# Rotary halves added in two wide operations and laid out by ScalarE, with the GLA levels half a unit later

### What is the reference?

```python
def rotary(x, pos):
    half = HEAD_DIM // 2
    ...
    x1, x2 = x[..., :half], x[..., half:]
    return jnp.concatenate([x1 * cos - x2 * sin, x1 * sin + x2 * cos], axis=-1)

def gla_chunk(S, q, k, v, log_f):
    b = jnp.cumsum(log_f, axis=1)
    ...
    w = jnp.where(mask, jnp.exp(jnp.where(mask, diff, 0.0)), 0.0)   # diff = b_t - b_s, t >= s
    scores = jnp.sum(q[:, :, None] * k[:, None, :] * w, axis=-1)
    intra = jnp.einsum('btsh,bshv->bthv', scores, v)
    inter = jnp.einsum('bthd,bhdv->bthv', q * jnp.exp(b), S)
    b_last = b[:, -1]
    S_new = (jnp.exp(b_last)[..., None] * S
             + jnp.einsum('bshd,bshv->bhdv', k * jnp.exp(b_last[:, None] - b), v))
    return S_new, intra + inter

def project(...):
    qa = rotary(heads(qa), pos)          # retention queries, 4 heads of 64
    ka = rotary(heads(ka), pos) * scale  # retention keys
```

### What was edited?

The rotary's subtraction and addition were eight operations of 32 rows on VectorE for the keys and eight for the queries, each writing straight to its place. Now each is one operation of 128 rows into a scratch tile (`r2` and `ssum`), and ScalarE copies the eight 32-row blocks to their places, four for each pair of heads, as a stage `apart`. In the slot tables the six levels, the two GLA transposes and the GLA state update move half a unit later; the GLA outputs and all of retention's stages stay where they are. A new semaphore, `rot_sum`, says that the sums are ready; `rot_ready` is now signalled by ScalarE.

```diff
     (5, 0): [("diag", GLA)],
-    (5, 1): [("level", 0)], (6, 0): [("level", 1)], (6, 1): [("level", 2)],
-    (7, 0): [("level", 3)], (7, 1): [("level", 4)], (8, 0): [("level", 5)],
-    (8, 1): [("tok", GLA, "v")], (9, 0): [("tok", GLA, "k")], (9, 1): [("kv", GLA)],
+    (6, 0): [("level", 0)], (6, 1): [("level", 1)], (7, 0): [("level", 2)],
+    (7, 1): [("level", 3)], (8, 0): [("level", 4)], (8, 1): [("level", 5)],
+    (9, 0): [("tok", GLA, "v")], (9, 1): [("tok", GLA, "k")], (10, 0): [("kv", GLA)],
     (10, 1): [("out", GLA)], (11, 0): [("out_s", GLA)],
     (11, 1): [("diag", RET)],
...
-ROTARY = {(8, 0): (RK, 0), (8, 1): (RK, 1), (10, 0): (RQ, 0), (10, 1): (RQ, 1)}
+ROTARY = {(8, 0): RK, (10, 0): RQ}
+for _slot, _first, _g in (((8, 1), RK, 0), ((9, 0), RK, 1), ((10, 1), RQ, 0), ((11, 0), RQ, 1)):
+    ACT_STEPS[_slot] = ACT_STEPS.get(_slot, []) + [("apart", _first, _g)]
...
+                        elif what == "apart":
+                            _, first, g = st
+                            dst, c = rk if first == RK else rq, slice(g * T, (g + 1) * T)
+                            if layer and first == RK:
+                                for s in range(2):
+                                    act.wait_ge(sems[f"stored{s}"], nth(f"stored{s}", 0))
+                            act.wait_ge(sems["rot_sum"], nth("rot_sum", 1 + (first == RQ)))
+                            for p in range(2):
+                                s32 = slice(32 * (2 * g + p), 32 * (2 * g + p) + 32)
+                                nc.scalar.activation(dst[64 * p:64 * p + 32, c], r2[s32, :], ACT.Copy)
+                                ins = nc.scalar.activation(dst[64 * p + 32:64 * p + 64, c], ssum[s32, :], ACT.Copy)
+                            ins.then_inc(sems["rot_ready"], 1)
...
                         if n == RQ:
-                            dve.wait_ge(sems["rot_ready"], nth("rot_ready", 2))
+                            dve.wait_ge(sems["rot_sum"], nth("rot_sum", 1))
...
-                    def rotary(first, g):
-
-                        dst = rk if first == RK else rq
-                        if layer and first == RK and g == 0:
-                            for s in range(2):
-                                dve.wait_ge(sems[f"stored{s}"], nth(f"stored{s}", 0))
+                    def rotary(first):
+
                         dve.wait_ge(sems["unit_read"], nth("unit_read", first + 2))
-                        c = slice(g * T, (g + 1) * T)
-                        for p in range(2):
-                            s32 = slice(32 * (2 * g + p), 32 * (2 * g + p) + 32)
-                            nc.vector.tensor_tensor(dst[64 * p:64 * p + 32, c], rot[0][s32, :], sq[0][s32, :], ALU.subtract)
-                            ins = nc.vector.tensor_tensor(dst[64 * p + 32:64 * p + 64, c], rot[1][s32, :],
-                                                          sq[1][s32, :], ALU.add)
-                        ins.then_inc(sems["rot_ready"], 1)
+                        if first == RQ:
+                            dve.wait_ge(sems["rot_ready"], nth("rot_ready", 2))
+                        nc.vector.tensor_tensor(r2[:, :], rot[0][:, :], sq[0][:, :], ALU.subtract)
+                        nc.vector.tensor_tensor(ssum[:, :], rot[1][:, :], sq[1][:, :], ALU.add) \
+                            .then_inc(sems["rot_sum"], 1)
```

More of the change, by code:

```diff
@@ L100 @@
     pe_out_s=2, outs_act=2, outs_dve=4, centred=2, gn_var=2, gn_act=6, gn_done=4, pe_back=2, back_read=4,
-    rot_ready=4, ret_scaled=2, o_cleared=1, s_cleared=1, part_hi=8, part_lo=8, pe_heads=4, heads_act=4,
+    rot_sum=2, rot_ready=4, ret_scaled=2, o_cleared=1, s_cleared=1, part_hi=8, part_lo=8, pe_heads=4, heads_act=4,
     pe_score=8, score_dve=32, max_ready=8, exp_done=8, norm_done=8, pe_score_s=4, score_s_dve=8, exp_s=4,
@@ L268, in hybrid_encoder @@
             "pe_out_s", "outs_act", "outs_dve", "centred", "gn_var", "gn_act", "gn_done",
-            "pe_back", "back_read", "rot_ready", "ret_scaled", "o_cleared", "s_cleared",
+            "pe_back", "back_read", "rot_sum", "rot_ready", "ret_scaled", "o_cleared", "s_cleared",
             "part_hi", "part_lo", "pe_heads", "heads_act", "pe_score", "score_dve", "max_ready", "exp_done", "norm_done",
@@ L1158, in _ @@
                         if (n, half) in ROTARY:
-                            rotary(*ROTARY[(n, half)])
+                            rotary(ROTARY[(n, half)])
                         if half == 0 and n > GATE + 1:
```

### Where does the old version spend its time?

How to read it: one execution, slowest core, us unless ns; L and a number is a source line. 1 busy time by engine, 2 the same in 40 slices (tenths; PEclk the granted TensorE clock), 3 DMA queues, 4 the chain that set the end, 5 groups by cost and what they waited for, 6 DMA issues and landing times. The chain is left out here.

```text
span 1419.0 us, 28637 instructions
## 1 busy us (share of the span) xinstructions
PE 1386.3 (98%) x12590; PEld 1344.8 (95%) x12590; DVE 776.7 (55%) x1224; ACT 521.3 (37%) x859; POOL 147.1 (10%) x107
## 2 busy tenths in 40 slices
PE   8999999999999999999999999999999999999996
PEld 8899898899999999999998998989999999999996
DVE  6897767745434334344768967675453343433433
ACT  5333556633223223123433345565331231322331
POOL 0200000031110110200202000001301102002012
PEclk9999999999999999999999999999999999999997
DMA  6113333222222222222221224422222222222211
GB/s 230 61 65 100 95 118 95 78 102 90 88 81 87 89 90 90 90 90 89 77 75 46 67 88 132 134 74 77 88 90 90 90 90 90 85 82 88 89 61 63
DMA packets 50635, 127.82 MB, mean 90 GB/s; under 512 B 8400, under 2 KB 17744, under 8 KB 50512
## 3 DMA queue, kind: packets, MB, share of 16 engines
q1 hardware_dynamic: 50224, 125.44, 26.7%
q10 hardware_dynamic: 288, 0.55, 0.1%
HBM read 118.77 MB, written 7.21 MB: 89 GB/s over the span
## 5 line engine op out<-in xcount | busy, mean ns | idle before, releaser
L1302 PE MATMUL PS<-xhi,whi 128*128 128x272 f32 x1920 | 565.0, 294 | 4.0 <-DVE wlo L767 3.1
L1302 PE MATMUL PS<-xhi,wlo 128*128 128x272 f32 x1920 | 557.2, 290 | 0.0
L1302 PE MATMUL PS<-xlo,whi 128*128 128x272 f32 x1920 | 554.8, 289 | 0.0
L767 DVE TENSOR_TENSOR wlo<-raw,whi 128x1024 fp32r<-128x1024 f32 x200 | 252.9, 1264 | 386.1 <-ACT whi L467 385.3
L467 ACT ACTIVATE whi<-raw 128x1024 fp32r<-128x1024 f32 x200 | 211.5, 1059 | 548.4 <-PE PS L1302 543.9
L1302 PEld LDWEIGHTS PS<-xhi,whi 128*128 128x128 f32 x1920 | 363.2, 189 | 15.5 <-issue 9.7
L1302 PE MATMUL PS<-zhi,wlo 128*128 128x272 f32 x1280 | 371.0, 290 | 0.0
L1302 PE MATMUL PS<-zhi,whi 128*128 128x272 f32 x1280 | 368.8, 288 | 0.4 <-DVE wlo L767 0.4
L1302 PE MATMUL PS<-zlo,whi 128*128 128x272 f32 x1280 | 368.7, 288 | 0.0
L1302 PEld LDWEIGHTS PS<-xlo,whi 128*128 128x128 f32 x1920 | 363.8, 189 | 0.2
L1302 PEld LDWEIGHTS PS<-xhi,wlo 128*128 128x128 f32 x1920 | 363.3, 189 | 0.0
(11 more groups left out here) (226 smaller groups left out, 1050.3 us busy)
## 6 DMA issues: line engine op xcount, KB each, us to landing
raw<-in_wu SPq DMA_DIRECT2D x199, 512.0 KB, 3.4
Bh<-in_bias SPq DMA_DIRECT2D x16, 256.0 KB, 4.1
h<-in_x SPq DMA_DIRECT2D x8, 272.0 KB, 6.1
out_k_t<-att_k SPq DMA_DIRECT2D x8, 272.0 KB, 4.4
out_y_t<-y SPq DMA_DIRECT2D x8, 272.0 KB, 2.7
kct<-in_ck SPq DMA_DIRECT2D x8, 256.0 KB, 3.1
cvb<-in_cv SPq DMA_DIRECT2D x8, 256.0 KB, 4.7
out_v_p<-vtk SPq DMA_DIRECT2D x8, 256.0 KB, 2.2
```

The costliest lines, as they stand in the source:

```text
L767: nc.vector.tensor_tensor(wlo[n % SPL][:, :], raw[n % RAW][:, :], f32(whi[n % SPL][:, :]), ALU.subtract).then_inc(sems["w_lo"], 1)
L1302: return nc.tensor.matmul(out, lhsT, rhs, start=start, stop=stop, skip_group_check=True)
```

### What were the times without the change?

| | |
|---|---|
| median of three runs | 1419.89 us (1417.8 to 1420.12) |
| the profiled execution's own time | 1420.84 us |
| its span in the trace | 1419.0 us |
| mean granted TensorE clock | 0.991 |
| TensorE busy | 1386.3 us, 98% of the span |
| VectorE busy | 776.7 us, 55% |
| ScalarE busy | 521.3 us, 37% |
| GpSimd busy | 147.1 us, 10% |

### Did it help?

Slower: a run takes 0.57% more time than it did.

| | before | after |
|---|---|---|
| median | 1419.25 us (6 runs, 1417.8 to 1420.12) | 1427.84 us (6 runs, 1425.98 to 1428.4) |
| ratio of the times | | 1.0057, 95% interval 1.0045 to 1.0068 |
| the profiled execution's own time | 1420.84 us | 1425.98 us |
| its span | 1419.0 us | 1423.9 us |
| TensorE busy | 1386.3 us | 1386.6 us |

What follows compares the result with a forecast made beforehand. TensorE was taken as the bound, so only its waits move the time. Per layer -1.8 - 0.6 + 0.8 + 0.4 + 3.4 = +2.2 us, two layers +4.4 on 1419.9: 1424.3 us, between 1417.5 and 1429.

Steps and rivals of the forecast that it cites:

- retention's diagonal products wait for the queries' copies on ScalarE: Retention's diagonal: the last query copies end 3.4 us after TensorE could start, a new wait in each layer.
- the square of the GLA outputs: ScalarE, after VectorE's additions: takes 1.06 us, done at about 6.8 us after the GLA output products start.
- the sample's part: ScalarE, between the query copies: the sample's copy, exchange with VectorE and square, 1.2 us.
- The chain: ScalarE, from GLA outputs to last query copy: ends 13.8 us after the GLA output products start.
- Gain of the half unit: First GLA level and retention's key transposes: waits of 1.8 us and 0.6 us go in each layer.
- Wait of the GLA value transposes: Before the GLA value transposes: 0.6 us wait grows by some 0.8 us, VectorE being shared with the keys' rotary.
- State update against half a unit of products: GLA state chain: 3.15 us no longer fits under 3.0 us of products, some 0.4 us new wait per layer.
- The forecast's way to a faster kernel: Both layers: query copies end about when needed, 1.8 and both 0.6 us return, 1415 us; faster given 0.13.

### Why was the prediction right in direction and mechanism, and short in size?

The change moves retention's rotary from narrow VectorE operations to wide ones plus ScalarE copies, and the GLA levels, transposes and state update half a unit later. TensorE is the bound, 97 to 98% busy, and its waits set the time. The forecast was 1424.3 us (1417.5 to 1429), +4.4 us; measured were 1427.84 us, +8.6 us.

**Main cause: retention's diagonal products wait for the queries' copies on ScalarE, 3.8 us in each layer, and TensorE's clock falls with each wait.** The forecast said that ScalarE would still be copying when TensorE could start, because the eight copies stand behind the GLA outputs in its program, with a weight copy between them, and gave the wait 3.4 us. It is 3.8 us. With the queries' rotary alone put back on VectorE the kernel took 1414.83 us, 13.0 us less, and the wait was gone with no other in its place; with all copies on ScalarE but the levels in their old slots the wait was again 3.8 us and the time 1432.59 us. The forecast took 0.6 us for a copy; in the trace their starts lie 0.67 us apart, which adds 0.5 us over eight copies, while the square of the GLA outputs was done 0.3 us earlier than forecast and the sample's part took 0.1 us more. The chain ended 14.1 us after the start of the GLA output products, where 13.8 was forecast. (The Trainium skill, ScalarE: Activation LUTs, section "What ACT_TABLE_LOAD costs", gives about 186 ns plus 0.833 ns for each column, 639 ns for 544 columns: the 650 ns of one copy agree. It also has back-to-back operations overlap by about 93 ns, which this row of copies doesn't do; two 128x512 reads of PSUM in a row, 1.08 us together, do.)

**Gain of the half unit: right in size.** The half unit was to take away the first GLA level's wait of 1.8 us for VectorE to read the diagonal's scores, and the 0.6 us before retention's key transposes. Both are gone. The 1.8 us were back with the levels in their old slots, so they are the half unit's. The 0.6 us were gone there too, and also with the half unit alone, so they are not the half unit's alone.

**Wait of the GLA value transposes: right in size.** It was to grow by 0.8 us from 0.6 and is 1.5 us: the wide additions of the keys stand between the last two levels' reads on VectorE. With the narrow operations in that place and the levels in the new slots it was 3.2 us.

**State update against half a unit of products: right, a little small.** 0.4 us of new wait was forecast, because the state's chain of 3.15 us on VectorE is longer than half a unit of products, 3.0 us; 0.6 us was measured. The wait ended with an operation that the forecast left out: the sample frames' state, 0.46 us, stands behind the 3.15 us, and both took 3.54 us together (93.87 to 97.41 us).

**What failed: the sum ended at the waits.** The waits of TensorE in the stretch of the change grew as follows in the two profiled executions, over both layers:

| TensorE waits for | before | after |
|---|---|---|
| the query copies (diagonal of retention) | 0 | 7.6 |
| the last level's read (GLA value transposes) | 1.3 | 3.0 |
| the state (GLA outputs) | 0 | 1.2 |
| the diagonal's read (first level) | 3.7 | 0 |
| the scaled keys (transposes) | 1.1 | 0 |
| level products on VectorE | 1.0 | 0.5 |
| sum | 7.1 | 12.3 |

That is +5.2 us where +4.4 us was forecast. Over the whole program the waits grew by 4.6 us, since some elsewhere were shorter in this execution, above all one for the weights at the start (2.9 and 2.2 us). The 3 to 4 us that are left of the measured 8.6 are no wait: after an idle stretch of 3.8 us TensorE's granted clock was 0.51 from 111 to 118 us, and the big products there started 0.23 us apart in place of 0.13. The forecast had no term for it. With 3.96 us of throwaway products in place of the idle stretch the clock stayed at 1.00 and the kernel took 1423.78 us, 4.1 us less, though the diagonal started no earlier than the copies' end. (The Trainium skill, TensorE: Matmul & The Clock Gate, section "What's actually happening", has an idle array gated down to 1.2 GHz and full speed only after it has been busy again; the trace agrees, with 0.50 behind the wait.)

The two profiled executions don't show this difference: both have a granted clock of 0.991 over the whole span, and their spans differ by 4.9 us, about the waits. The one of before fell to the lower level three times for a short while, at 1.7 us each, once behind its 1.8 us wait in the second layer and twice outside the stretch of the change; the one of after lost 3.4 and 1.7 us behind its two waits of 3.8 us. The one of before, 1420.84 us, is slower than all its six timed runs, while the one of after, 1425.98 us, is the fastest of its six. The medians differ by more: the granted clock is 0.989 to 0.991 in the six runs of after, and 0.990 to 0.995 in 19 runs of before.

One remainder stays open: the queries back on VectorE gained 13.0 us, of which the waits are 7.6 and the clock, by the run with the throwaway products, 4.1; 1.3 us are not placed.

The forecast's way to a faster kernel was that the query copies end about when they are needed and the 1.8 us and both 0.6 us come back in each layer. That adds up to 6.0 us and 1413.9 us, where it said 1415, and both lie below the range that it gave. The copies did not end in time, and the wait of the value transposes grew.

### What carries over to other kernels?

An engine's spare time is worth something only at the place in its program where the new work stands. ScalarE was 37% busy and had 7.18 us of idle time right before the stage that the copies were put behind, but their input was ready only 0.9 us before that time ended. Ask first when the moved work's input is there; then count the queue from the event that starts it to the operation that TensorE needs, and compare it with TensorE's own path. Take the two parts of a mixed change apart: here the keys' half with the later slots was a gain (1414.83 against 1419.26 us) that the queries' half turned into a loss (1427.84 us). And where TensorE is the bound, price a wait of some microseconds with the slow clock behind it, here about half as much again.

### What did the runs show of the hardware?

- A wait of TensorE costs more than its length. Behind 3.8 us idle the granted clock was 0.5 for about 7 us in the first layer (3.4 us lost) and for about 4 us in the second, where the windows of the changed kernel read as below (1.7 us lost), though the wait was the same. The loss varies between waits of the same length.

```profile
809.00:810.00 1.00, 0.00 (x0) 1.00 0.00 1
810.00:811.00 1.00, 0.88 (x52) 0.91 0.75 86
811.00:812.00 1.00, 1.00 (x33) 0.50 0.92 348
...
814.00:815.00 1.00, 1.00 (x9) 0.89 0.00 0
815.00:816.00 1.00, 1.00 (x10) 1.00 0.00 0
```

- A shorter wait can do it too, and need not. In the kernel before the first level's 1.8 us wait was followed by a clock of 1.00 in the first layer and by this in the second (windows of before, TensorE):

```profile
746.00:747.00 1.00, 0.00 (x0) 1.00 0.00 0
747.00:748.00 1.00, 0.51 (x32) 0.99 0.00 0
748.00:749.00 1.00, 1.00 (x15) 0.50 0.00 0
...
751.00:752.00 1.00, 1.00 (x35) 0.81 0.42 164
```

In the same execution the clock also fell behind a wait of 1.1 us at 148.6 us; with the change the same wait was followed by 1.00.

- Throwaway products that filled the two waits for the query copies (3.96 us for 3.8) gave 4.1 us back. They are no repair: with the queries' rotary on VectorE, and so without the waits, the kernel was 9.0 us faster still.
- An operation on VectorE takes the same time on 32 partitions as on 128: 0.71 to 0.72 us for 32x544 and for 128x544. ScalarE took 0.65 us for a copy of 32x544, and 0.65 us for one of 128x544 elsewhere in the same kernel.
